# Stick-breaking attention from one sigmoid a head, with differences of neighbouring values

## What was changed

The sum is taken in its second form. ScalarE computes one sigmoid a head, in place; VectorE's scan of it gives M, which is transposed directly, and the multiplication `key_weights` is gone. The value tiles hold v[s-1] - v[s]. For that ScalarE writes every scaled value block to `vtok`, DMAs move it down by one token into `vback` (rows in pieces of 112, 15 and 1), and VectorE subtracts (`values_step`); high and low parts are then made of the difference. The last token's own value is kept, by one row of block 7 and the tile `behind`, which adds one matmul a head to 4 of the 16 units and one for each of 8 heads with two halo columns, where j now runs to 8 instead of 6. GpSimd's subtractions for B_K[1] and B_Q[1] stand ahead of its wait for the first key and query block, one memset remains behind it; ScalarE's copies of these two blocks stay behind `values_hi(7)`.

```diff
...
         hkey = at("hkey", 155.25, [P], F32R)
-        mq = at("mq", 156, [2, 2, HALF + 1], F32)
-        at_keys = at("at_keys", 164.25, [2, HALF], F32)
+        mq = at("mq", 156, [2, 2, HALF], F32)
         split_a = [at(f"split_a{n}", 168.25 + 4 * n, [4, 2, P], F32R) for n in range(2)]
-        h_m, h_a = at("h_m", 176.25, [3 * 256 + 1], F32), at("h_a", 179.5, [3 * 256], F32)
+        h_m, behind = at("h_m", 176.25, [3 * 256 + 1], F32), at("behind", 180.25, [2, P], F32R)
         ysb = [at(f"ysb{n}", 182.5 + 1.03125 * n, [W], F32) for n in range(2)]
...
         mvs = at("mvs", 203, [2, 4, P], F32R)
+        vtok = at("vtok", 187, [BLOCKS, HALF], F32)
+        vback = [at(f"vback{n}", kb, [4, HALF], F32) for n, kb in enumerate((143, 156))]
...
                                  wall[B_V[p]][:, 2 * P * q:2 * P * q + 2 * P]).then_inc(sig(f"v_in{q}"), 16)
+            def values_back(n):
+                j = 2 * n
+                dst = vback[n // 2][:, j % 4:j % 4 + 2, :]
+                sy.wait_ge(sig("v_out"), j + 2)
+                for a, z in ((1, 113), (113, P)):
+                    sy.dma_start(dst[a:z], vtok[a - 1:z - 1, j:j + 2, :]).then_inc(sig(f"v_back{n}"), 16)
+                if n:
+                    sy.dma_start(dst[0:1], vtok[P - 1:P, j - 1:j + 1, :]).then_inc(sig(f"v_back{n}"), 16)
+                else:
+                    sy.dma_start(dst[0:1, 1:2], vtok[P - 1:P, 0:1, :]).then_inc(sig(f"v_back{n}"), 16)
             sy.dma_start(vec[:, :], vecs).then_inc(sig("vec_in"), 16)
...
             sy.dma_start(pcnt[:, :, :], cnt).then_inc(sig("cnt_in"), 16)
-            for b in STAGE1[0:8]:
+            for n in range(3):
+                values_back(n)
+            for b in STAGE1[0:2]:
+                weights(b)
+            values_back(3)
+            for b in STAGE1[2:8]:
                 weights(b)
...
                 pool.memset(hq[n][:, :], 0.0).then_inc(sig("hq_zero"), 1)
+            pool.memset(vback[0][0:1, 0, :], 0.0).then_inc(sig("v_first"), 1)
             weight_lo(B_K[0])
             weight_lo(B_Q[0])
-            pool.wait_ge(*marked("acc_done"))
-            pool.memset(mq[:, 0, :, HALF:], 1.0).then_inc(sig("one_ready"), 1)
+            weight_lo(B_K[1])
+            weight_lo(B_Q[1])
             block_used(pool, B_K[0])
...
             pool.memset(h_m[:, :], 1.0).then_inc(sig("halo_clear"), 1)
-            pool.memset(h_a[:, :], 0.0).then_inc(sig("halo_clear"), 1)
-            weight_lo(B_K[1])
-            weight_lo(B_Q[1])
             for u in range(UNITS):
...
                     z = ps[:, Z_BANK + h, c0:]
-                    sc.activation(mq[:, u % 2, h, c0:HALF], z, ACT.Sigmoid, scale=-0.125)
-                    sc.activation(z, z, ACT.Sigmoid, scale=0.125).then_inc(sig("beta_ready"), 1)
+                    sc.activation(z, z, ACT.Sigmoid, scale=-0.125).then_inc(sig("beta_ready"), 1)
             def weights_hi(u, h):
...
                 ready(sc, use)
-                sc.wait_ge(sig("halo_clear"), 2)
-                sc.activation(h_m[rows, keys], z, ACT.Sigmoid, scale=-0.125)
-                freed(sc.activation(h_a[rows, keys], z, ACT.Sigmoid, scale=0.125), use)
+                sc.wait_ge(sig("halo_clear"), 1)
+                freed(sc.activation(h_m[rows, keys], z, ACT.Sigmoid, scale=-0.125), use)
             def halo_view(use, first, count):
...
                     .then_inc(sig("sq_ready"), 1)
+            def values_out(j):
+                ready(sc, f"v{j}")
+                sc.activation(vtok[:, j, :], bank(f"v{j}"), ACT.Copy, scale=rtok[:, j, 0:1]).then_inc(sig("v_out"), 1)
             def values_hi(j):
-                ready(sc, f"v{j}")
+                sc.wait_ge(sig("v_step"), j + 1)
                 sc.activation(vst[:, :, j, 0:64], bank(f"v{j}").rearrange("p (n d) -> p n d", d=64),
-                              ACT.Copy, scale=rtok[:, j, 0:1]).then_inc(sig("v_hi"), 1)
+                              ACT.Copy).then_inc(sig("v_hi"), 1)
             def token_norm(a):
...
             sc.wait_ge(sig("rtok_ready"), 1)
-            for j in range(7):
+            for j in range(6):
+                values_out(j)
+            values_hi(0)
+            values_hi(1)
+            values_out(6)
+            for j in range(2, 6):
                 values_hi(j)
+            values_out(7)
+            values_hi(6)
             token_norm(0)
...
             copy_hi(B_Q[1])
-            sc.wait_ge(sig("one_ready"), 1)
             betas(0)
...
                 for h in range(2):
-                    m = mq[:, u % 2, h, c0:HALF][:, ::-1]
+                    z = ps[:, Z_BANK + h, c0:][:, ::-1]
                     ve.wait_ge(sig("beta_ready"), 2 * u + h + 1)
-                    ve.tensor_tensor_scan(m, m, ps[:, Z_BANK + h, c0:][:, ::-1], mq[:, u % 2, h, HALF:], ALU.mult,
-                                          ALU.bypass).then_inc(sig("product"), 1)
-                ve.wait_ge(sig("product"), 2 * u + 2)
-                if u % 2 == 0:
-                    link(ve.tensor_copy(mq[:, 1, :, HALF:], mq[:, 0, :, c0:c0 + 1]))
-            def key_weights(u):
-                c0 = first_col(u)
-                for h in range(2):
-                    wait(ve, "a_turned", 2 * (u - 1) + h + 1)
-                    ve.tensor_tensor(at_keys[:, h, c0:], ps[:, Z_BANK + h, c0:], mq[:, u % 2, h, c0 + 1:], ALU.mult)\
-                        .then_inc(sig("a_ready"), 1)
+                    wait(ve, "a_turned", 2 * (u - 2) + h + 1)
+                    if u % 2 == 0:
+                        start = ones[:, 0:1]
+                    else:
+                        ve.wait_ge(sig("product"), 2 * (u - 1) + h + 1)
+                        start = mq[:, 0, h, first_col(u - 1):first_col(u - 1) + 1]
+                    ve.tensor_tensor_scan(mq[:, u % 2, h, c0:][:, ::-1], z, cst[:, c0:HALF], start, ALU.mult, ALU.bypass)\
+                        .then_inc(sig("product"), 1)
             def weights_low(u, h):
...
                 m = h_m[:, 0:3 * 256][:, ::-1]
-                link(ve.tensor_tensor_scan(m, m, h_a[:, :][:, ::-1], h_m[:, 3 * 256:], ALU.mult, ALU.bypass))
-                ve.tensor_tensor(h_a[:, :], h_a[:, :], h_m[:, 1:], ALU.mult).then_inc(sig("halo_a"), 1)
+                ve.tensor_tensor_scan(m, m, m, h_m[:, 3 * 256:], ALU.mult, ALU.bypass).then_inc(sig("halo_a"), 1)
             def halo_lo():
...
                 ve.tensor_tensor(acc[:, :], acc[:, :], xsq[k % 2][:, :], ALU.add).then_inc(sig("sq_used"), 1)
+            def values_step(j):
+                y = bank(f"v{j}")
+                if j == 0:
+                    ve.wait_ge(sig("v_first"), 1)
+                ve.wait_ge(sig(f"v_back{j // 2}"), 48)
+                ve.wait_ge(sig("v_out"), j + 1)
+                ve.scalar_tensor_tensor(y, y, rtok[:, j, 1:2], vback[j // 4][:, j % 4, :], ALU.mult, ALU.add).then_inc(sig("v_step"), 1)
             def values_lo(j):
                 ve.wait_ge(sig("v_hi"), j + 1)
-                freed(ve.scalar_tensor_tensor(vst[:, :, j, 64:128],
-                                              bank(f"v{j}").rearrange("p (n d) -> p n d", d=64),
-                                              rtok[:, j, 0:1], vst.bitcast(F32)[:, :, j, 0:64],
-                                              ALU.mult, ALU.subtract), f"v{j}")
+                freed(ve.tensor_tensor(vst[:, :, j, 64:128], bank(f"v{j}").rearrange("p (n d) -> p n d", d=64),
+                                       vst.bitcast(F32)[:, :, j, 0:64], ALU.subtract), f"v{j}")
             ve.wait_ge(sig("vec_in"), 16)
...
             ve.tensor_copy(later[:, :], late)
+            ve.tensor_copy(behind[:, 0, :], ones)
+            ve.tensor_scalar(behind[:, 1, :], ident, 0.0, None, ALU.mult)
             ve.tensor_scalar(never[:, :], ident, -1e30, None, ALU.mult).then_inc(*mark("late_ready"))
...
             ve.wait_ge(sig("hq_zero"), 2)
-            for j in range(7):
-                values_lo(j)
+            ve.wait_ge(sig("rtok_ready"), 1)
+            ve.tensor_scalar(rtok[:, 0:7, 1], rtok[:, 0:7, 0], -1.0, None, ALU.mult)
+            link(ve.scalar_tensor_tensor(rtok[:, 7, 1:2], late[:, P - 1:], rtok[:, 7, 0:1], rtok[:, 7, 0:1], ALU.mult,
+                                         ALU.subtract))
+            values_step(0)
+            for j in range(1, 7):
+                values_step(j)
+                values_lo(j - 1)
+            values_lo(6)
+            values_step(7)
             ve.wait_ge(sig("r_ready"), 1)
...
             products(0)
-            key_weights(0)
             key_read(1, 0)
...
                 weights_low(u, 1)
-                if u + 1 < UNITS:
-                    key_weights(u + 1)
                 beside(u, 3)
...
                     emptied(pe, "v5")
-                wait(pe, "a_ready", 2 * u)
+                wait(pe, "product", 2 * u)
                 for h in range(2):
...
                 c0 = first_col(u)
-                pe.wait_ge(sig("a_ready"), 2 * u + h + 1)
```

(20 more changed lines are left out.)

## The program it belongs to

```python
z = einsum('bqhd,bkhd->bhqk', qb, kb) * Dh ** -0.5
mask = s_idx[None, :] < t_idx[:, None]
log_beta = log_sigmoid(z)
log_1m_beta = where(mask, log_sigmoid(-z), 0.0)
cum = cumsum(log_1m_beta, axis=-1)
log_a = log_beta + cum[..., -1:] - cum
a = where(mask, exp(log_a), 0.0)
out = einsum('bhqk,bkhd->bqhd', a, vb)
```

## Baseline

| what | value |
|---|---|
| median of 3 runs | 518.56 us (517.03 to 518.72) |
| profiled execution, its own time | 523.33 us |
| its span, slowest core (2) | 521.5 us, other cores 509.2 to 521.4 us |
| PE, DVE, ACT, POOL busy | 477.2, 261.9, 255.9, 217.1 us |
| granted TensorE clock, mean of core 2 | 0.927 |
| PE busy in the stretch 150 to 310 us | 135.5 of 160 us |
| L649, the high copy of a weight block, on ACT | 1,056 ns |
| L1883, halo value matmuls, on PE | 48 in 6.0 us |
| weight loads of 512 KB, issue to landing | 3.7 us median, 6.0 us between 55 and 110 us |

### Its profile

The page is one execution under the profiler, slowest core; times in us unless marked ns, Lnnn a source line. Parts: engine busy times, 40 slices in busy tenths (PEclk is TensorE's granted clock), DMA queues, the critical chain, the costliest instruction groups (busy, mean ns, idle before and its releaser), DMA issues.

```text
span 521.5 us, 7541 instructions; the slowest of 8 cores (509.2 to 521.5 us)
## 1 busy us (share of the span) xinstructions
PE 477.2 (91%) x2938; PEld 417.2 (80%) x2938; DVE 261.9 (50%) x454; ACT 255.9 (49%) x459; POOL 217.1 (42%) x136
## 2 busy tenths in 40 slices
PE   1999979999978978997678999999999999998997
PEld 1888766877867767986567999999999998777776
DVE  2992143675649775868857244334334321334331
ACT  4853303545448775693596485344434642234520
POOL 0030031322227254253949594987888730002200
PEclk9999998999998988978788889899999988889999
DMA  7940310202053032215121264455555599742001
GB/s 194 284 141 0 103 60 0 82 7 75 3 200 127 11 112 82 82 6 198 40 80 43 52 232 162 162 173 192 177 188 181 193 292 342 277 162 80 2 0 41
DMA packets 21891, 63.05 MB, mean 121 GB/s; under 512 B 2912, under 2 KB 7648, under 8 KB 21856
## 3 DMA queue, kind: packets, MB, share of 16 engines
q1 hardware_dynamic: 21856, 62.57, 37.1%
HBM read 62.04 MB, written 0.52 MB: 120 GB/s over the span
## 4 chain that ended last, share of the span: by engine, by line
PE 52%; DVE 4%; ACT 4%; issue 2%; POOL 1%; DVEq 0%; ACTq 0%
PE ps L1786 10%; PE ps L1787 10%; PE ps L1788 10%; PE ps L2203 8%; PE ps L2188 3%; PE ps L2272 1%; PE ps L1843 1%; PE ps L1814 1%; PE ps L1830 1%; PE ps L1883 1%; PE ps L2247 1%; PE ps L1798 1%; DVE weights_a L1159 1%; PE ps L2251 1%; PE ps L2261 1%
## 5 line engine op out<-in xcount | busy, mean ns | idle before, releaser
L455 POOL TENSOR_TENSOR weights_a<-weights_in_a,weights_a 128x1024 fp32r<-128x1024 f32 x52 | 124.9, 2417 | 108.6 <-ACT weights_a L649 108.3
L1787 PE MATMUL ps<-xl,weights_a 128*128 128x258 f32 (+3 forms) x408 | 124.7, 306 | 0.0
L1786 PE MATMUL ps<-xh,weights_a 128*128 128x258 f32 (+3 forms) x280 | 91.8, 328 | 4.9 <-POOL weights_a L455 3.9
L1788 PE MATMUL ps<-xh,weights_a 128*128 128x258 f32 (+3 forms) x280 | 88.2, 315 | 0.0
L1787 PEld LDWEIGHTS ps<-xl,weights_a 128*128 128x128 f32 x408 | 81.9, 201 | 1.5
L649 ACT ACTIVATE weights_a<-weights_in_a 128x1024 fp32r<-128x1024 f32 x54 | 56.7, 1056 | 34.2 <-DMA weights_in_a<-in_w 34.2
L1786 PEld LDWEIGHTS ps<-xh,weights_a 128*128 128x128 f32 x280 | 57.2, 204 | 14.5 <-issue 8.4
L1788 PEld LDWEIGHTS ps<-xh,weights_a 128*128 128x128 f32 x280 | 57.1, 204 | 2.1
L1786 PE MATMUL ps<-xl,weights_a 128*128 128x258 f32 (+1 forms) x176 | 50.5, 287 | 0.0
L1788 PE MATMUL ps<-xl,weights_a 128*128 128x258 f32 (+1 forms) x176 | 50.3, 286 | 0.0
L2103 PE MATMUL ps<-weights_a,xh 128*128 128x512 f32 x128 | 34.8, 403 | 11.0 <-ACT weights_a L809 11.0
(11 more groups left out here) (288 smaller groups left out, 1029.2 us busy)
## 6 DMA issues: line engine op xcount, KB each, us to landing
weights_in_a<-in_w SPq DMA_DIRECT2D x70, 512.0 KB, 3.7
weights_in_b<-in_w SPq DMA_DIRECT2D x20, 512.0 KB, 3.7
xin<-in_x SPq DMA_DIRECT2D x8, 512.0 KB, 8.9
weights_in_c<-in_w SPq DMA_DIRECT2D x8, 512.0 KB, 7.5
weights_in_a<-in_w SPq DMA_DIRECT2D x16, 128.0 KB, 7.4
xs<-in_x SPq DMA_DIRECT2D x1, 1032.0 KB, 9.5
weights_in_e<-in_w SPq DMA_DIRECT2D x2, 512.0 KB, 15.1
xw<-in_mem SPq DMA_DIRECT2D x2, 512.0 KB, 7.3
```

Source lines behind the costliest of these rows:

```text
L455: pool.tensor_tensor(wlo[s][:, :, :], wraw[s][:, :, :], whf[s][:, :, :], ALU.subtract).then_inc(sig(f"w_lo{s}"), 1)
L1786: pe.matmul(dst, whi[s][:, k, :], a, start=(n == 0), stop=False)
L1787: pe.matmul(dst, whi[s][:, k, :], z, start=False, stop=False)
L1788: ins = pe.matmul(dst, wlo[s][:, k, :], a, start=False, stop=(n == KC - 1))
```

## Expected

TensorE was taken to set the pace, with idle time to win at 74 to 78 us and in the units from 150 to 310 us. 518.6 - 5 - 9 + 4.5 = 509 us, 500 to 517.5 us in 8 cases of 10.

## Timing with the edit

The kernel now needs 3.4% less time.

The ratio of the time after to the time before is 0.9664, with a 95% interval of 0.9634 to 0.9694: from 518.2 us to about 500.8 us, 17.4 us less. The profiled execution after is the one of 500.56 us. That of before took 523.33 us, some 5 us above its median, so the distance between the two traces (521.5 and 498.8 us for the slowest core) is larger than the gain. The execution of 500.72 us has a median core of 497.9 us where the profiled one has 493.6 us, so a single trace fixes a part of the gain only to a few microseconds.

The account below looks back on a forecast made before the run.

Parts of the forecast that it names:

- The earlier subtraction takes some 5 us at the start: Start of the units: GpSimd's subtraction for the second key block put ahead saves waiting and slow clock, minus 5 us, plus or minus 2.
- A third of the idle time from 150 to 310 us and some clock, 9 us in all: Attention units: shorter path from scores to transposes wins a third of TensorE's 24.5 us idle, minus 9 us, plus or minus 6.
- The added matmuls cost 4.5 us: On TensorE: 8 attention matmuls of 0.31 us and 16 small ones of about 0.125 us add 4.5 us.
- If the values come back late, the kernel is slower, 522 us: Second key block: values back only after some 75 us make TensorE wait 10 us, 522 us; chance of slower 0.10.

## Afterwards

### Why the prediction was right on the direction, and where its sum was wrong

The kernel went from 518.2 to about 500.8 us, a ratio of 0.9664 (0.9634 to 0.9694). The main cause is that, in each of the 16 attention units, the way from the scores to the transposes lost one sigmoid a head on ScalarE and one operation a head on VectorE: with both put back into the new kernel, 8.7 of the 17.4 us were lost again (0.9832; by the intervals, 5 to 12 us). The second cause is GpSimd's order at the start, its subtraction for the second key block moved ahead of a wait: made alone in the old kernel it saves 5.8 us (0.9888). The third is one VectorE instruction, the multiplication for the two halo columns, worth 3.8 us by the units of a trace and 6.4 us by a single time. The forecast was 509 us with a range of 500 to 517.5 us, and the result lies at its low edge, because the gain was almost twice the one summed.

- **"The earlier subtraction takes some 5 us at the start": held.** The first transposes start 4.9 us earlier (88.8 to 83.9 us, median of the cores). The way that it went held as well: on the slowest core the last returned rows were forecast at 66 us and used at 67.46, the weight copy was forecast to be done at 72 us and GpSimd began behind it at 72.86, and TensorE went on at 75.25, forecast 74.6. Of the wait of 3.90 us, 0 to 3.16 us remain by core. With the order alone nothing of it remains and the first transposes start at 82.3 us, so the values' detour, out to `vtok` and back moved by one token, is put down as 1.6 us; no run changed it alone.
- **"A third of the idle time from 150 to 310 us and some clock, 9 us in all": right in mechanism and right in size for what it named, the size in part by luck.** The two sigmoids and two operations of each unit gave 8.7 us (their return cost that). The third was a guess without a row behind it, and the two do not add: put back alone the operation cost 0.6 us and the sigmoid 3.5 us. The gain came only in units 6 to 15, where TensorE waits; from unit 0 to unit 6 the distance is 58.8 us before, 59.0 with both put back and 59.0 after. The gain is not the sum of the operations' times: 32 sigmoids and 32 multiplications took 18.4 and 19.4 us before, and most of that is off the path.
- **The step that failed is what the sum left out: VectorE's multiplication for the halo.** The prediction priced what every unit loses and not what happens once. That multiplication took 2.93 us before, stood just ahead of the low part that unit 9's transposes need, and made TensorE wait 3.76 us there. With it taken out of the old kernel, order changed, the wait was 0.79 us and the units took 182.4 us in place of 186.2. A further 4 us or so of the units' gain was in no term either, and its cause stays open (below).
- **"The added matmuls cost 4.5 us": somewhat too much.** Without them the units of the new kernel take 168.8 us against 172.1 and the median span 490.9 against 493.6 us, so about 3 us; by the times alone anything from 1 to 5 us is possible.
- **"If the values come back late, the kernel is slower, 522 us": did not happen.** The transfers of 448 KB landed after 3.4 us (median). VectorE waited 5.51 us for the first and 7.04 us for the last of them, while TensorE worked without a break up to 72.8 us; the delay reached it only as the 1.6 us above.

Summed from the runs: order - 5.8, detour + 1.6, both operations - 8.7, halo's multiplication - (3.8 to 6.4), added matmuls + 3 gives -13.7 to -16.3 us, against -17.4: 1 to 4 us stay unassigned. By the units of the traces it is some 4.5 us: from the old kernel with the order changed to the new one they fell by 14.1 us, and the three parts that act in them (3.8, 9.1 for both operations, 3.3 the other way) make 9.6. The parts come from different surroundings and need not add exactly.

Part of the gain is TensorE's clock. The mean granted clock, median over the cores, is 0.950 to 0.955 in the executions of before that are compared here, 0.958 with GpSimd's order alone, 0.969 with both operations put back and 0.972 after. (The profiled execution of before has 0.932, as its late part ran in stretches at 0.81.) At the start it fell from its upper level, 2.4 GHz, to its lower, 1.2 GHz, while TensorE waited for the subtraction: from 75 to 85 us its mean was 0.66 with the wait of 3.90 us, 0.83 with that of 2.17 us, and 1.00 on all cores with the order alone, where there is no such wait. The Trainium skill, "TensorE: Matmul & The Clock Gate", "Part 1: The HAM clock gate", says that "the default state is throttled, and activity releases the throttle"; in these stretches the trace agrees. Within the units, from the first transposes to the last, TensorE was idle for 22.7 us before and 13.2 us after, and the mean clock rose from 0.907 to 0.936. So some 9 us of the units' gain of 13.6 us is waiting that went. The rest, and what made up for the added matmuls, is put down to the clock by elimination only.

### What to carry to other kernels

Shortening a chain beside TensorE pays only where TensorE waits: here nothing in units 0 to 5, and in units 6 to 15 all of their 13.8 us, the halo's part included. Price the instructions that occur once as carefully as those of the loop, by what stands right behind them: without a single operation of 2.93 us a wait of 3.76 us fell to 0.79. Two reliefs on one path need not add: alone they gave back 0.6 and 3.5 us, together 8.7.

### What the runs showed of the hardware that was not expected

VectorE operations with two inputs in SBUF take much longer while GpSimd subtracts. The halo's scan of 768 columns takes 2.77 us in all cores before, where it starts 1.2 us behind a subtraction, and 1.81 us after, where it starts first. That the operands of the scan changed too is not the reason: the kernel after with both operations put back has the new scan, 1.15 us behind a subtraction, and it takes 2.84 us. The multiplication takes 2.93 us, while one of 512 columns out of PSUM takes 0.65 us; by columns that would be about 1 us (an estimate from that row). It starts while GpSimd's second subtraction runs, which ends at 180.90 us in the rows below, and itself ends 0.82 us behind that:

```profile
177.75 3.15 POOL L455 TENSOR_TENSOR weights_a<-weights_in_a,weights_a 128x1024 fp32r<-128x1024 f32 x1 [0.63 <-ACT weights_a L649]
```

```profile
178.78 2.94 DVE L1249 TENSOR_TENSOR h_a<-h_a,h_m 128x768 f32<-128x768 f32 x1
```

So most of its 2.93 us is waiting, and that subtraction, begun while the scan ran, takes 3.15 us in place of 2.36. In the kernel after GpSimd pays instead: when the scan started first, at 171.77 us, GpSimd's two subtractions, the first beside it, took 6.28 us in place of 4.67 (the two at 72.86 us), here in the timelines of core 5:

```profile
171.77 1.81 DVE L1271 TENSOR_TENSOR_SCAN h_m<-h_m 128x768 f32<-128x768 f32 x1
```

```profile
171.83 6.28 POOL L476 TENSOR_TENSOR weights_a<-weights_in_a,weights_a 128x1024 fp32r<-128x1024 f32 x2 [8.04 <-ACT weights_a L668]
```

The Trainium skill, "SBUF — State Buffer", "Who interferes with whom", says that a VectorE instruction with two SBUF inputs contends with a GpSimd instruction that reads SBUF, and that the order of issue decides who waits. The traces agree on both points.
